# Compression matmuls with two token positions stacked in 128 rows, and six half z blocks moved into the sample attention

## The chip, the core and the metric

The kernel runs on one core of one Trainium2 chip. TensorE (PE in the profile) multiplies matrices, VectorE (DVE), ScalarE (ACT) and GpSimd (POOL) do the elementwise work, and SyncE (SP) issues nearly all DMAs. Each engine takes its instructions in program order, and engines wait for each other through semaphores. The metric is the device time of one execution in microseconds, and lower is better.

## What is computed

Two decoder layers run over 520 token columns: 512 of one prompt and 8 of eight samples with 256 cached positions each. In a layer a half-step FFN is followed by one combined projection `z = h @ w_in`, by three mixers (A sparse attention, B gated DeltaNet, C HGRN2), a merge and a second half-step FFN. The part that matters here is the compression inside A:

```python
def nsa_compress(rows, pe, w1, w2, k_gain):
    ...
    ch = rows.reshape(B, n_chunk, CMP_STRIDE, 2, NSA_KV, HEAD_DIM)
    ...
    for m in range(n_part):
        pe_m = pe[:, m * CMP_STRIDE:(m + 1) * CMP_STRIDE].transpose(1, 0, 2)[:, :, None, :]
        w1_m = w1[:, m * CMP_STRIDE:(m + 1) * CMP_STRIDE]
        hid = hid + jnp.einsum('bcrkgd,krdh->bckgh', ch + pe_m, w1_m)[:, m:m + n_blk]
    comp = jnp.einsum('bnkgh,khd->bnkgd', jax.nn.silu(hid), w2)
    ck = rms_norm(comp[:, :, 0], k_gain)
    cv = comp[:, :, 1]
```

Every 16 positions a block of 32 positions (64 dims each, for keys and values k = 0, 1 and two groups g = 0, 1) is multiplied with `w1` to 128 hidden values, summed over the 32 positions. The prompt gives 31 blocks per group and the cached pages of the samples the rest. Attention then has three branches (compressed, selected, window), for the samples and for the prompt.

## The kernel before

All tensors lie transposed, with the 520 tokens along the free dimension. A weight block of 1024 x 128 is called a tile. SP fetches each tile as fp32 into one of two `raw` buffers (`fetch`, L2047), ACT splits off its fp16 high part (`split_hi`, L2052) and POOL its low part (`split_lo`, L2056), and PE multiplies three fp16 products per 128 rows. SP's program is one list, so a fetch stands behind whatever SP has to issue ahead of it.

The z projection of a layer has tiles s = 0 to 43. Tiles 0 to 9 are the ten attention blocks (`z_block`, matmuls at L2066). ACT takes each out of PSUM (L427) and then splits the tile that is four further on; so behind block 9 ACT splits tile 13, and only after that it goes on to the squares of the q and k norms (L694), for which PE waits (L680, L106). Tiles 10 and 11 hold small weights (`z_small`), and tiles 12 onward hold the blocks zi = 10 and on.

While those blocks run, SP issues the compression's inputs between the fetches: at s = 5 it waits for h and loads one half of `w1` (L208), and for each of s = 5 to 12 a small loop loads two cached pages (`load_cmp_pages`, L211 to L213: read the page number, compute addresses, one DMA). The prompt's part of `cmpT` is written by ACT (L424, L425), beside its eviction of blocks 4 and 5.

After the norms PE runs the compression (L254): 128 matmuls in fp32 that take 64 rows each, the groups g = 0 and g = 1 in the lower and the upper half of the rows; the moving operand is every 16th column of `cmpT`, 161 or 160 columns. Then comes the sample attention (scores L303, L309, L311, compressed scores of the prompt L287, transposes L325 and L328, values L333, L335, L340), and the softmax of the compressed branch on DVE and ACT (L595 to L615). Its step `cn` must be over before the prompt's attention starts.

The prompt's attention is a pipeline of 32 "pairs" (L355 scores, L366 transposes, L392 values). In each of its first 24 steps PE also runs one half of a z block (`z_half`, 24 matmuls of 128 x 260 at L2102), for blocks zi = 10 to 21 in order, and ACT takes the half out. In steps 9 to 32 DVE also does one unit of the DeltaNet convolution (`vector_conv`, L1317 and L1319). The z blocks 22 to 25 follow.

Of the kernel before, what the change touches and what calls it, by code (L numbers as in the profile page):

```python
# [20 lines left out]
P = 128  # L21
# [45 lines left out]
RING = 6  # L67

# [47 lines left out]
def attention_plan(m):  # L116
# [6 lines left out]
    cmpT = part(5200, 2 * CMPW, 2)  # L123
    w1 = [part(10384, 32 * P, 32), blocks_of(m["mixed"][:, 4 * N:4 * N + 32 * P], 32)]
    hs = part(14480, 4 * NBLK).rearrange("p (k g n) -> p k g n", k=2, g=2)
    sqr = part(15120, 2 * N, 2)
    ckT = part(16160, NBLK)
    peb = part(16320, 2)
# [45 lines left out]
               n_v + ["ck", "qm", "g64", "sb0", "sn0", "sb1", "sn1", "sb2", "sn2", "so"]  # L174
               + ["cb", "cn"])
# [12 lines left out]
    def z_of(step):  # L188

        return 10 + step // 2, step % 2  # L190

    class Plan:
        def load(self, e, l):

            e.dma_start(winK, m["ins"]["win_k"][l].rearrange("p (b n) -> p b n", b=B)).then_inc(cached, 16)
            e.dma_start(winV, m["ins"]["win_v"][l].rearrange("p (b n) -> p b n", b=2 * B)).then_inc(cached, 16)
            e.dma_start(w1[1], m["ins"]["w1"][l, 1].rearrange("p (r n) -> p r n", r=32)).then_inc(cmp_in, 16)
# [35 lines left out]
        def tensor(self, pe, l):  # L233
# [11 lines left out]
            pe.wait_ge(cmp_in, 16 * 18 * (l + 1))  # L245
# [45 lines left out]

            v_("ck")
            v_("qm")
            s_("vrow")
            pe.wait_ge(cached, 16 * 18 * (l + 1))
            for b in range(3):
                if b < 2:
# [7 lines left out]
                    mm.then_inc(*T_.step(f"st{b}"))  # L305
                    s_(f"st{b}")
# [24 lines left out]

            s_("spt2")
# [10 lines left out]


            v_("so")
# [50 lines left out]
            for i in range(PAIRS + 5):  # L396
                if i < PAIRS:
                    scores(i)
                if i < 24:
                    m["z_half"](pe, l, *z_of(i), 0, 4)  # L400
                at = i - 3
                if 0 <= at < PAIRS:
                    if at % 8 == 0:
# [7 lines left out]
                if i < 24:  # L411
                    m["z_half"](pe, l, *z_of(i), 4, KD)

        def scalar(self, e, l):
# [6 lines left out]
            for zi in range(10):  # L421
                e.wait_ge(m["z_ready"], ZT * l + zi + 1)
                if zi in (4, 5):
                    e.activation(cmpT[:, zi - 4, 0:HALF], pair[zi % 2][:, 0, 0:HALF], ACT.Copy)  # L424
                    e.activation(cmpT[:, zi - 4, HALF:T], pair[zi % 2][:, 1, 0:T - HALF], ACT.Copy)  # L425
# [14 lines left out]
            for k in range(2):  # L440
                t_(f"hs{k}")
                e.activation(peb[:, k:k + 1], pair[2 + k][:, 0, NBLK:NBLK + 1], ACT.Copy).then_inc(*S_.step(f"peb{k}"))
                e.drain()
                for g in range(2):
                    e.activation(hs[:, k, g, :], pair[2 + k][:, g, 0:NBLK], ACT.Silu,
                                 bias=peb[:, k:k + 1]).then_inc(*S_.step(f"hs{k}{g}"))
# [9 lines left out]
            for b in range(2):  # L456
                e.activation(vrow[:, b, 0:4, :], bank(4 + b).rearrange("p (t n) -> p t n", t=4), ACT.Copy)
            e.activation(vrow[0:B, :, 4, :], bank(6)[0:B, 0:2 * P].rearrange("p (b n) -> p b n", b=2),
                         ACT.Copy).then_inc(*S_.step("vrow"))
            for b in range(3):  # L460
                if b < 2:
# [3 lines left out]
                    e.activation(stb, bank(0)[:, 0:P], ACT.Copy).then_inc(*S_.step(f"st{b}"))  # L465
                v_(f"sb{b}")
# [6 lines left out]
                if b < 2:  # L473
                    e.activation(spt[0:B, 192 * b + 128:192 * b + 192], bank(2)[0:B, 128:192],
                                 ACT.Copy).then_inc(*S_.step(f"spt{b}"))
            v_("cb")
            e.activation(pcb, scb, ACT.Exp).then_inc(*S_.step("ce"))

# [25 lines left out]
            for i in range(PAIRS + 4):  # L504
# [7 lines left out]
                if 1 <= i < 25:  # L512
                    m["D"].scalar_half(e, l, *z_of(i - 1))
                if i < PAIRS:
                    exp(i)
                if 1 <= i < 25 and z_of(i - 1)[1]:
                    tile = m["z_tile"](z_of(i - 1)[0])
# [3 lines left out]
        def pool(self, e, l):  # L521
            for i in range(PAIRS):
# [7 lines left out]
                if i < 24 and z_of(i)[1]:  # L530
                    tile = m["z_tile"](z_of(i)[0])
                    m["split_lo"](e, l * TILES + 4 + tile, tile)

        def vector(self, e, l):
# [3 lines left out]
            def s_(n):  # L538
# [4 lines left out]
            e.memset(cmpT[:, :, T + B * PAST:CMPW], 0.0)  # L543
            e.drain()
            e.tensor_copy(cmpT[0:HD, :, T + B * PAST:CMPW],
                          m["vec_of"]("pe")[0:HD, :].rearrange("p (k r) -> p k r", k=2)).then_inc(padded, 1)
# [23 lines left out]
            e.tensor_reduce(g64[0:64, :], gw, AX_X, ALU.add).then_inc(*V_.step("g64"))  # L570
            for b in range(3):
# [12 lines left out]
            t_("spv")  # L584
            for g in range(2):
                o = slice(HD * g, HD * g + HD)
                e.tensor_copy(o_a[o, :, T:N].rearrange("p c b -> p b c"),
                              bank(3)[o, 0:64].rearrange("p (b c g) -> p b c g", c=4, g=2)[:, :, :, g])
            e.drain().then_inc(*V_.step("so"))
            m["D"].vector_pads(e, l)  # L590
# [24 lines left out]
            e.tensor_tensor(p32, p32, fac[:, 32:64].unsqueeze(2).to_broadcast([P, 32, NPB]), ALU.mult).then_inc(*V_.step("cn"))  # L615

# [27 lines left out]
            for i in range(PAIRS + 4):  # L644
# [10 lines left out]
                if 9 <= i < 33:  # L655
                    m["D"].vector_conv(e, l, (i - 9) // 8, (i - 9) % 8)
# [1249 lines left out]
def hybrid_step_kernel(nc, ins, outs):  # L1906
    ctx = ExitStack()
    with ctx:
# [211 lines left out]
        def _(sp):  # L2120
# [11 lines left out]
            for l in range(L):  # L2132
# [27 lines left out]
                for s in range(44):  # L2160
# [7 lines left out]
                    if s == 5:  # L2168
                        A.load_cmp(sp, l)
                    if 5 <= s < 5 + B:  # L2170
                        A.load_cmp_pages(sp, l, PAGES * (s - 5))
                    if s == 16:
                        A.write_back(sp, l)
                        D.load(sp, l)
# [564 lines left out]
```

## Time and profile before

| | |
|---|---|
| Time, median of 3 runs | 3432.5 us (3431.77 to 3433.53) |
| The profiled execution | 3434.73 us; its span in the trace is 3432.9 us |
| PE busy | 92% of the span, mean granted clock 0.926 of full speed |
| DVE, ACT, POOL busy | 31%, 32%, 33% |
| DMA | 283.03 MB, mean 82 GB/s |

The two layers follow each other with the same program, and layer 1 stands 1699.9 us behind layer 0. "Busy" counts an engine's own instructions; a PE that is busy at half its clock counts as busy too, so the granted clock has to be read beside it. The profiled execution is 2.2 us above the median of the runs.

### The profile page before, as it was taken

What the parts mean: (1) busy time and instruction counts of PE and PEld (TensorE: products, weight loads), DVE (VectorE), ACT (ScalarE), POOL (GpSimd) and SP (SyncE); (2) the same over time, 40 slices, a digit from 0 to 9 for tenths busy, and PEclk for the clock granted to TensorE, in tenths of its full rate; (3) what the DMA queues carried; (4) which work ended last, traced back from release to release, by engine and by line L of the source; (5) the groups of instructions that cost most, each with busy time, mean ns of one, the idle gap of its engine ahead of it and who ended that gap; (6) DMA issues with size and microseconds to landing.
All of it is one profiled execution on the core that took longest, in us unless ns stands there. A gap on an engine that the chain in (4) does not pass through costs nothing.

```text
span 3432.9 us, 70214 instructions
## 1 busy us (share of the span) xinstructions
PE 3152.3 (92%) x29452; PEld 2729.0 (79%) x29452; DVE 1057.7 (31%) x1987; ACT 1091.1 (32%) x1848; POOL 1128.3 (33%) x664
## 2 busy tenths in 40 slices
PE   6999898987888998999989998989889799989998
PEld 5888797767777887888878887976578688878887
DVE  3221201444244335221132212025442434352212
ACT  3332321552223223332233323225512132233322
POOL 3443320433121332444434433114231213424434
PEclk9999986999897998999999999869998879989999
DMA  4343320200121232333334433101102303323333
GB/s 143 111 149 90 114 83 9 58 29 14 50 92 55 88 123 72 98 98 89 103 91 129 129 93 120 61 21 56 32 2 67 111 26 93 120 74 98 98 92 117
DMA packets 87638, 283.03 MB, mean 82 GB/s; under 512 B 13330, under 2 KB 26514, under 8 KB 84882
## 3 DMA queue, kind: packets, MB, share of 16 engines
q1 hardware_dynamic: 87298, 278.54, 26.3%
q8 instruction: 156, 2.56, 0.3%
q10 hardware_dynamic: 144, 1.60, 0.1%
q14 instruction: 40, 0.33, 0.0%
HBM read 265.01 MB, written 15.09 MB: 82 GB/s over the span
## 4 chain that ended last, share of the span: by engine, by line
issue 54%; PE 22%; POOL 19%; DVE 3%; ACT 1%; POOLq 1%; DMA 1%; DVEq 0%; ACTq 0%; SPq 0%
POOL w_lo L2056 18%; PE pair L2066 4%; PE pair L2102 4%; PE pair L254 2%; PE pair L355 1%; PE pair L392 1%; PE pair L366 1%; PE pair L303 1%; PE pair L340 1%; PE pair L106 1%; PE pair L680 1%; PE pair L1007 1%; PE pair L1009 0%; PE pair L917 0%; DVE arena L1416 0%
## 5 line engine op out<-in xcount | busy, mean ns | idle before, releaser
L2056 POOL TENSOR_TENSOR w_lo<-raw,w_hi 128x1024 f16<-128x1024 f32 x452 | 992.3, 2206 | 1804.8 <-ACT w_hi L2052 1804.8
L2075 PE MATMUL pair<-arena,w_hi 128*128 128x260 f16 x4096 | 696.2, 277 | 28.2 <-DVE arena L2511 16.4
L2066 PE MATMUL pair<-h_hi,w_hi 128*128 128x260 f16 x2368 | 664.8, 281 | 44.9 <-issue 28.0
L2066 PE MATMUL pair<-h_lo,w_hi 128*128 128x260 f16 x2368 | 662.1, 280 | 0.0
L2066 PE MATMUL pair<-h_hi,w_lo 128*128 128x260 f16 x2368 | 662.0, 280 | 0.0
L2052 ACT ACTIVATE w_hi<-raw 128x1024 f16<-128x1024 f32 x452 | 463.8, 1050 | 583.4 <-PE pair L2075 389.7
L2075 PE MATMUL pair<-h_hi,w_hi 128*128 128x260 f16 x2176 | 599.4, 275 | 1.4 <-ACT mixed L1764 1.4
L2075 PE MATMUL pair<-h_lo,w_hi 128*128 128x260 f16 x2176 | 599.3, 275 | 0.0
L2075 PE MATMUL pair<-h_hi,w_lo 128*128 128x260 f16 x2176 | 599.2, 275 | 0.0
L2075 PE MATMUL pair<-arena,w_lo 128*128 128x260 f16 x2048 | 566.7, 277 | 0.0
L2075 PEld LDWEIGHTS pair<-arena,w_hi 128*128 128x128 f16 x4096 | 403.0, 99 | 88.9 <-POOL w_lo L2056 26.5
L2066 PEld LDWEIGHTS pair<-h_hi,w_hi 128*128 128x128 f16 x2368 | 237.1, 100 | 86.9 <-issue 43.5
L2066 PEld LDWEIGHTS pair<-h_hi,w_lo 128*128 128x128 f16 x2368 | 235.2, 99 | 38.4
L2066 PEld LDWEIGHTS pair<-h_lo,w_hi 128*128 128x128 f16 x2368 | 237.1, 100 | 35.6
L2075 PEld LDWEIGHTS pair<-h_hi,w_hi 128*128 128x128 f16 x2176 | 214.6, 99 | 31.0 <-ACT mixed L1764 1.8
L2075 PEld LDWEIGHTS pair<-h_hi,w_lo 128*128 128x128 f16 x2176 | 213.8, 98 | 29.6
L2075 PEld LDWEIGHTS pair<-h_lo,w_hi 128*128 128x128 f16 x2176 | 213.9, 98 | 29.3
L2380 ACT ACTIVATE arena<-pair 128x260 f32<-128x260 f32 x176 | 67.3, 382 | 512.5 <-PE pair L2075 259.2
L2075 PEld LDWEIGHTS pair<-arena,w_lo 128*128 128x128 f16 x2048 | 202.4, 99 | 29.0
L2508 DVE TENSOR_TENSOR arena<-arena,pair 128x260 f32<-128x260 f32 x176 | 74.5, 423 | 488.1 <-ACT arena L2380 488.1
L2511 DVE TENSOR_TENSOR arena<-arena 128x260 f32 x176 | 132.5, 753 | 234.2 <-ACT arena L2386 234.2
L528 POOL TENSOR_SCALAR arena<-arena,gate 128x128 f32<-128x128 f32 (+3 forms) x128 | 78.5, 623 | 376.2 <-DVE arena L630 376.2
(401 smaller groups left out, 3659.6 us busy)
## 6 DMA issues: line engine op xcount, KB each, us to landing
raw<-in_w_up SPq DMA_DIRECT2D x180, 512.0 KB, 3.7
raw<-in_w_z SPq DMA_DIRECT2D x84, 512.0 KB, 3.6
raw<-in_w_dn SPq DMA_DIRECT2D x64, 512.0 KB, 3.5
raw<-in_w_mg SPq DMA_DIRECT2D x48, 512.0 KB, 3.6
raw<-in_w_dn SPq DMA_DIRECT2D x32, 384.0 KB, 3.1
raw<-in_w_wb SPq DMA_DIRECT2D x24, 512.0 KB, 3.5
raw<-in_w_out SPq DMA_DIRECT2D x16, 512.0 KB, 3.6
arena<-in_slc_pages SPq DMA_DIRECT2D x32, 128.0 KB, 3.1
```

Source lines behind the costliest of these rows:

```text
L106: mm = pe.matmul(pair[w * g:w * g + w, a, c0 - a * HALF:c1 - a * HALF], f, ident[:, c0 - SUMS[j]:c1 - SUMS[j]], start=True, stop=True)
L254: mm = pe.matmul(pair[2 + k][:, g, 0:n], w1[k][o, r, :], cmpT[o, k, r:r + 16 * (n - 1) + 1:16], start=(r == 0), stop=(r == 31))
L303: mm = pe.matmul(bank(0)[:, 64 * k + 8 * s:64 * k + 8 * s + 8], kk, qm[:, 8 * s:8 * s + 8], start=True, stop=True)
L528: e.tensor_scalar(pbuf[:, z, g, 0:w], pbuf[:, z, g, 0:w], fac[:, 2 * i + g:2 * i + g + 1], gate_tile(gate, t)[:, 8 + 8 * b + p:9 + 8 * b + ...
L2052: e.activation(w_hi[s % 4], raw[s % 2], ACT.Copy).then_inc(w_hi_done, 1)
L2056: e.tensor_tensor(w_lo[s % 4], raw[s % 2], w_hi[s % 4], ALU.subtract).then_inc(w_split, 1)
L2066: mm = pe.matmul(out, w[s % 4][:, k, :], xx[:, k, a * HALF:(a + 1) * HALF], start=(k == 0 and p == 0), stop=(k == KD - 1 and p == 2))
L2075: mm = pe.matmul(out, w[s % 4][:, kw, :], xx(kx), start=(first and i == 0 and p == 0), stop=(last and i == len(ks) - 1 and p == 2))
L2102: mm = pe.matmul(bank(6 + a)[:, 0:HALF], w[z_tile(zi) % 4][:, k, :], xx[:, k, a * HALF:(a + 1) * HALF], start=(k == 0 and p == 0), stop=(k ...
L2380: act_e.activation(sg[:, q, :], pair[q][:, 0, 0:HALF], ACT.Silu).then_inc(silu_done, 1)
L2508: dve.tensor_tensor(sg[:, q, :], sg[:, q, :], pair[q][:, 1, 0:HALF], ALU.mult).then_inc(gu_free, 1)
L2511: dve.tensor_tensor(act_lo[:, c, cols], sg[:, q:q + 1, :], act_hi[:, c, cols], ALU.subtract).then_inc(act_done, 1)
```

## The change

- Compression: `cmpT` becomes `cmp2`, in which the lower 64 rows hold the tokens and the upper 64 rows the same tokens one position on. A matmul thus takes two positions in 128 rows, and both groups side by side in its columns: 32 matmuls of 128 rows x 322 columns take the place of 128. The moving operand is still every 16th column.
- To fill `cmp2`, each page takes four DMAs of 64 rows instead of one of 128 rows, and the prompt's part comes by eight DMAs from `kvT` (the new `load_cmp`, at s = 12) instead of four instructions of ACT. Both halves of `w1` are loaded ahead of the z blocks.
- z halves: six of the 24 are cut into twelve quarters of 12 matmuls (`fill`) and put into the sample attention. The other 18 stand at pair steps 0 to 11, 13, 14, 16, 17, 19 and 20. The convolution's units move to steps 3 to 18 and 22 to 29.
- DVE does the compressed softmax ahead of the copy of the samples' output ("so"), so `cn` no longer waits for the samples' values ("spv"); PE waits for "so" at pair step 3. `D.load` moves from s = 16 to s = 18.

```diff
+HALF_AT = {step: EARLY + i for i, step in enumerate((0, 1, 2, 3, 4, 5, 6, 7, 8, 9, 10, 11, 13, 14, 16, 17, 19, 20))}
+CONV_AT = {step: i for i, step in enumerate((*range(3, 11), *range(11, 19), *range(22, 30)))}
...
+    def hidden(k):
+
+        return bank(4 + 2 * k)[:, 0:2 * (NBLK + 1)].rearrange("p (g n) -> p g n", g=2)
...
         def load_cmp(self, e, l):
 
-            e.wait_ge(m["h_done"], 8 * (3 * l + 2))
-            e.sem_inc(m["turns"], 1)
-            e.dma_start(w1[0], m["ins"]["w1"][l, 0].rearrange("p (r n) -> p r n", r=32)).then_inc(cmp_in, 16)
+            e.wait_ge(m["z_used"], ZT * l + 6)
+            for k in range(2):
+                for g in range(2):
+                    for odd in range(2):
+                        e.dma_start(cmp2[HD * odd:HD * odd + HD, k, g, 0:T - odd],
+                                    kvT[HD * g:HD * g + HD, k, odd:T]).then_inc(cmp_in, 16)
...
-                e.dma_start(cmpT[:, :, bass.DynSlice(T + P * i, P)],
-                            m["ins"]["cmp_pages"][bass.DynSlice(l * NPOOL + page, 1)]
-                            .rearrange("a p (k n) -> p (a k) n", k=2)).then_inc(cmp_in, 16)
+                rows = m["ins"]["cmp_pages"][bass.DynSlice(l * NPOOL + page, 1)].rearrange("a p (k n) -> p (a k) n", k=2)
+                for g in range(2):
+                    for odd in range(2):
+                        e.dma_start(cmp2[HD * odd:HD * odd + HD, :, g, bass.DynSlice(T - odd + P * i, P)],
+                                    rows[HD * g:HD * g + HD]).then_inc(cmp_in, 16)
...
             for k in range(2):
-                for r in range(32):
-                    for g in range(2):
-                        o = slice(HD * g, HD * g + HD)
-                        n = NBLK + (g == 0)
-                        mm = pe.matmul(pair[2 + k][:, g, 0:n], w1[k][o, r, :],
-                                       cmpT[o, k, r:r + 16 * (n - 1) + 1:16], start=(r == 0), stop=(r == 31))
+                for i in range(16):
+                    mm = pe.matmul(hidden(k), w1[:, k, i, :], cmp2[:, k, :, 2 * i:2 * i + 16 * NBLK + 1:16],
+                                   start=(i == 0), stop=(i == 15))
...
+            def fill(n):
+                for _ in range(n):
+                    q = next(quarters)
+                    m["z_half"](pe, l, *z_of(q // 2), 4 * (q % 2), 4 * (q % 2) + 4)
...
                     mm.then_inc(*T_.step(f"st{b}"))
+                    fill(1)
                     s_(f"st{b}")
...
                     mm.then_inc(*T_.step("cs"))
+                fill(2)
                 v_(f"sn{b}")
...
+            fill(1)
             s_("spt2")
...
             mm.then_inc(*T_.step("spv"))
-
-
-            v_("so")
+            fill(3)
+            assert next(quarters, None) is None
             v_("cn")
...
-                if i < 24:
-                    m["z_half"](pe, l, *z_of(i), 0, 4)
+                h = HALF_AT.get(i)
+                if h is not None:
+                    m["z_half"](pe, l, *z_of(h), 0, 4)
...
-                if 9 <= i < 33:
-                    m["D"].vector_conv(e, l, (i - 9) // 8, (i - 9) % 8)
+                u = CONV_AT.get(i)
+                if u is not None:
+                    m["D"].vector_conv(e, l, u // 8, u % 8)
...
-                    if s == 5:
-                        A.load_cmp(sp, l)
+                    if s == 4:
+                        sp.wait_ge(h_done, 8 * (3 * l + 2))
                     if 5 <= s < 5 + B:
                         A.load_cmp_pages(sp, l, PAGES * (s - 5))
+                    if s == 12:
+                        A.load_cmp(sp, l)
```

SP's program of before, at the first of the eight page loops (the L211 to L213 rows run twice, once per page):

```order
L2047 DMA raw<-in_w_z 128x1024 [waits weight_split] x6
L208 DMA arena<-in_w 128x4096 [waits h_block_done]
L211 UNCONDITIONAL_BRANCH
L211 ISA
L212 TENSOR_LOAD page_ids
L212 ISA x2
L213 ISA
L213 DMA arena<-in_cmp_pages 128x2x128
L211 REGISTER_ALU
L211 COMPARE_AND_BRANCH
L2047 DMA raw<-in_w_z 128x1024 [waits weight_split]
```

The same place after the change (L2091 is the fetch, L225 to L230 the page loop):

```order
L2091 DMA raw<-in_w_z 128x1024 [waits weight_split,h_block_done]
L225 UNCONDITIONAL_BRANCH
L225 ISA
L226 TENSOR_LOAD page_ids
L226 ISA x2
L230 ISA
L230 DMA arena<-in_cmp_pages 64x2x128
L230 ISA
L230 DMA arena<-in_cmp_pages 64x2x128
...
L225 REGISTER_ALU
L225 COMPARE_AND_BRANCH
L2091 DMA raw<-in_w_z 128x1024 [waits weight_split]
```

Each turn of the loop now holds three more pairs of one ISA and one DMA, ahead of the next fetch. At the end of the eighth loop the eight copies stand ahead of the fetches of tiles 13 to 16:

```order
L225 COMPARE_AND_BRANCH
L221 DMA arena<-arena 64x512 [waits z_block_used]
L221 DMA arena<-arena 64x511
...
L221 DMA arena<-arena 64x512
L221 DMA arena<-arena 64x511
L2091 DMA raw<-in_w_z 128x1024 [waits weight_split] x4
```

Before, that fetch came right behind the loop. On PE, the start of the sample attention before was:

```order
L303 MATMUL pair<-arena 128x8 [waits attn_scalar_step,kv_cache_loaded,attn_vector_step]
L303 MATMUL pair<-arena 128x8 x15
L309 MATMUL pair<-arena 64x8 [waits attn_scalar_step]
L311 MATMUL pair<-const,arena 64x128 x2
L287 MATMUL pair<-arena 128x31 x8
L325 MATMUL pair<-const,arena 128x64 [waits attn_vector_step]
```

After the change (L324 was L303, L331 and L333 were L309 and L311, L300 was L287; L2146 is the z half):

```order
L324 MATMUL pair<-arena 128x8 x15
L2146 MATMUL pair<-h_hi,w_hi 128x260 [waits z_first_half_used,weight_split]
L2146 MATMUL pair<-h_lo,w_hi 128x260
...
L2146 MATMUL pair<-h_hi,w_lo 128x260
L331 MATMUL pair<-arena 64x8 [waits attn_scalar_step]
L333 MATMUL pair<-const,arena 64x128 x2
L300 MATMUL pair<-arena 128x31 x8
L2146 MATMUL pair<-h_hi,w_hi 128x260
```

Twelve z matmuls moved in ahead of the wait of the first L331, and 24 more follow ahead of the wait of the first transposes.

## Rows read from the trace of the kernel before

**Rows 1.** Windows: start:end sum, then busy per engine, PEclk, DMA share, GB/s.

```profile
490.50:525.80 35.30, 35.24 (x258) 33.45 (x260) 0.00 (x0) 2.13 (x4) 0.00 (x0) 0.95 0.11 46
525.80:588.40 62.60, 49.14 (x253) 44.34 (x254) 14.06 (x39) 10.01 (x26) 0.00 (x0) 0.51 0.04 12
592.00:742.10 150.10, 138.87 (x1053) 93.62 (x1050) 82.60 (x250) 73.88 (x211) 64.50 (x76) 0.99 0.15 43
...
2225.70:2288.30 62.60, 49.14 (x253) 44.41 (x252) 14.06 (x39) 10.01 (x26) 0.00 (x0) 0.51 0.04 11
```

**Rows 2.** Timeline of SP's queue: start, duration, line, transfer, count.

```profile
415.52 0.35 SPq L208 DMA_DIRECT2D arena<-in_w  x1
...
425.48 0.34 SPq L2047 DMA_DIRECT2D raw<-in_w_z  x1
...
426.77 0.59 SPq L213 DMA_DIRECT2D arena<-in_cmp_pages  x1
428.52 0.58 SPq L213 DMA_DIRECT2D arena<-in_cmp_pages  x1
...
442.03 0.57 SPq L2047 DMA_DIRECT2D raw<-in_w_sm  x1
...
457.49 25.14 SPq L2047 DMA_DIRECT2D raw<-in_w_z  x4
```

**Rows 3.** DMA issues: transfer, count, size, median us to landing.

```profile
raw<-in_w_z SPq DMA_DIRECT2D x84, 512.0 KB, 3.6
```

**Rows 4.** Timeline of ACT: start, duration, line, operands, count, idle before.

```profile
459.04 0.60 ACT L427 ACTIVATE arena<-pair 128x520 f32<-128x520 f32 x1 [3.79 <-PE pair L2066]
...
464.38 0.60 ACT L427 ACTIVATE arena<-pair 128x520 f32<-128x520 f32 x1 [3.79 <-PE pair L2066]
464.88 1.05 ACT L2052 ACTIVATE w_hi<-raw 128x1024 f16<-128x1024 f32 x1
466.04 1.16 ACT L694 ACTIVATE arena<-arena 128x520 f32<-128x520 f32 x2
```

**Rows 5.** The chain that ended last: start, duration, engine, tile, line, count.

```profile
467.42 11.38 PE pair L680 x60
...
490.56 35.23 PE pair L254 x254
...
545.57 6.94 PE pair L303 x32
...
588.45 3.58 PE pair L2102 x16
```

**Rows 6.** Windows of L254 alone: PE, PEld busy, PEclk, DMA share, GB/s.

```profile
492.95:496.36 3.41, 3.41 (x30) 3.38 (x28) 0.50 0.61 250
496.36:499.77 3.41, 3.41 (x28) 2.76 (x28) 1.00 0.00 0
```

**Rows 7.** Timeline of PE: start, duration, line, operands, count.

```profile
738.52 3.67 PE L392 MATMUL pair<-arena 128*64 128x256 f32 x32
...
660.04 0.27 PE L2102 MATMUL pair<-h_hi,w_hi 128*128 128x260 f16 x1
660.15 0.27 PE L2102 MATMUL pair<-h_lo,w_hi 128*128 128x260 f16 x1
```

**Rows 8.** Windows of eight pair steps each, columns as in the first group.

```profile
588.40:619.80 31.40, 30.84 (x250) 23.41 (x248) 6.73 (x45) 14.52 (x51) 12.34 (x17) 0.94 0.17 50
619.80:656.00 36.20, 35.49 (x285) 25.28 (x284) 19.74 (x67) 18.92 (x58) 15.96 (x20) 1.00 0.19 60
656.00:697.50 41.50, 40.64 (x317) 28.14 (x316) 23.85 (x68) 21.37 (x58) 18.28 (x20) 1.00 0.18 53
697.50:742.10 44.60, 35.50 (x227) 19.34 (x226) 32.79 (x75) 19.95 (x48) 17.91 (x21) 0.96 0.04 13
```

**Rows 9.** Lines by form: operands, count, busy, mean ns, idle before.

```profile
L355 PE MATMUL pair<-arena 64*128 64x128 f32 x4 | 0.8, 490 | 9.8 <-DVE arena L615 9.8
...
L1319 DVE SCALAR_TENSOR_TENSOR arena<-mixed,vec,arena 128x512 f32<-128x512 f32 x36 | 26.2, 768 | 0.0
L1317 DVE TENSOR_SCALAR arena<-mixed,vec 128x512 f32<-128x512 f32 x12 | 7.4, 658 | 0.0
```

More of the change, by code:

```diff
@@ L122, in attention_plan @@
     kvT = part(4 * N, 6 * N, 6)
[L123 to L128, printed above, removed]
+    cmp2 = part(5200, 4 * CMPW).rearrange("p (k g n) -> p k g n", k=2, g=2)
+    w1 = m["mixed"][:, 4 * N:4 * N + 32 * P].rearrange("p (k i n) -> p k i n", k=2, i=16)
+    hs = part(15568, 4 * NBLK).rearrange("p (k g n) -> p k g n", k=2, g=2)
+    sqr = blocks_of(m["mixed"][:, 0:2 * N], 2)
+    ckT = part(16208, NBLK)
+    peb = part(16368, 2)
     winK = part(16640, B * PAST, B)
@@ L186, in of_pair, with z_of @@
         return i // 8, i // 4 % 2, i % 4, i % RING, P * (i // 8 + 1)
-    def z_of(step):
-        return 10 + step // 2, step % 2
+    def z_of(h):
+        return 10 + h // 2, h % 2
+    def hidden(k):
+        return bank(4 + 2 * k)[:, 0:2 * (NBLK + 1)].rearrange("p (g n) -> p g n", g=2)
     class Plan:
@@ L289, in compressed_scores @@
                 return mm
+            quarters = iter(range(2 * EARLY))
+            def fill(n):
+                for _ in range(n):
+                    q = next(quarters)
+                    m["z_half"](pe, l, *z_of(q // 2), 4 * (q % 2), 4 * (q % 2) + 4)
             v_("ck")
             v_("qm")
+            v_("g64")
             s_("vrow")
@@ L459, in scalar, with half @@
                          ACT.Copy).then_inc(*S_.step("vrow"))
+            def half(h):
+                zi, a = z_of(h)
+                m["D"].scalar_half(e, l, zi, a)
+                if a:
+                    m["split_hi"](e, l * TILES + m["z_tile"](zi), m["z_tile"](zi))
             for b in range(3):
@@ L465, in scalar @@
                     e.activation(stb, bank(0)[:, 0:P], ACT.Copy).then_inc(*S_.step(f"st{b}"))
+                    if b:
+                        half(1)
                 v_(f"sb{b}")
@@ L475, in scalar @@
                                  ACT.Copy).then_inc(*S_.step(f"spt{b}"))
+                half((0, 2, 3)[b])
             v_("cb")
             e.activation(pcb, scb, ACT.Exp).then_inc(*S_.step("ce"))
+            half(4)
+            half(5)
             def exp(i):
@@ L511, in scalar @@
                     o_copy(at // 8 - 1)
-                if 1 <= i < 25:
-                    m["D"].scalar_half(e, l, *z_of(i - 1))
+                h = HALF_AT.get(i - 1)
+                if h is not None:
+                    m["D"].scalar_half(e, l, *z_of(h))
                 if i < PAIRS:
                     exp(i)
-                if 1 <= i < 25 and z_of(i - 1)[1]:
-                    tile = m["z_tile"](z_of(i - 1)[0])
+                if h is not None and h % 2:
+                    tile = m["z_tile"](z_of(h)[0])
                     m["split_hi"](e, l * TILES + tile, tile)
@@ L521, in pool @@
         def pool(self, e, l):
+            for h in range(1, EARLY, 2):
+                tile = m["z_tile"](z_of(h)[0])
+                m["split_lo"](e, l * TILES + 4 + tile, tile)
             for i in range(PAIRS):
@@ L529, in pool @@
                                     gate_tile(gate, t)[:, 8 + 8 * b + p:9 + 8 * b + p], ALU.mult, ALU.mult).then_inc(scaled, 1)
-                if i < 24 and z_of(i)[1]:
-                    tile = m["z_tile"](z_of(i)[0])
+                h = HALF_AT.get(i)
+                if h is not None and h % 2:
+                    tile = m["z_tile"](z_of(h)[0])
                     m["split_lo"](e, l * TILES + 4 + tile, tile)
@@ L541, in vector @@
             e.wait_ge(m["const_in"], 16)
-            e.memset(cmpT[:, :, T + B * PAST:CMPW], 0.0)
+            e.memset(cmp2[:, :, :, T + B * PAST:CMPW], 0.0)
             e.drain()
-            e.tensor_copy(cmpT[0:HD, :, T + B * PAST:CMPW],
-                          m["vec_of"]("pe")[0:HD, :].rearrange("p (k r) -> p k r", k=2)).then_inc(padded, 1)
+            codes = m["vec_of"]("pe").rearrange("p (k r) -> p k r", k=2)
+            for odd in range(2):
+                o = slice(HD * odd, HD * odd + HD)
+                a = e.tensor_copy(cmp2[o, :, :, T + B * PAST:CMPW - odd],
+                                  codes[o, :, odd:32].unsqueeze(2).to_broadcast([HD, 2, 2, 32 - odd]))
+            a.then_inc(padded, 1)
             e.tensor_scalar(qg, qscale, scalar_of("qg"), HD ** -0.5, ALU.mult, ALU.mult)
@@ L583, in vector @@
                                 ALU.mult, ALU.mult).then_inc(*V_.step(f"sn{b}"))
[L584 to L590, printed above, removed]
             s32 = scb.rearrange("p (h n) -> p h n", n=NPB)
@@ L615, in vector @@
             e.tensor_tensor(p32, p32, fac[:, 32:64].unsqueeze(2).to_broadcast([P, 32, NPB]), ALU.mult).then_inc(*V_.step("cn"))
+            t_("spv")
+            for g in range(2):
+                o = slice(HD * g, HD * g + HD)
+                e.tensor_copy(o_a[o, :, T:N].rearrange("p c b -> p b c"),
+                              bank(3)[o, 0:64].rearrange("p (b c g) -> p b c g", c=4, g=2)[:, :, :, g])
+            e.drain().then_inc(*V_.step("so"))
             def score(i, g):
```

28 lines of the change are left out of this document (17 added, 11 removed).

## The prediction, written before the changed kernel ran

> **What bounds the kernel now.** I read the windows by stage first, and both layers alike: the same stage of layer 1 shows the same busy times [rows 1], so I work everything out for layer 0 and double it. The reader is to see three different limits. The compression (490.5 to 525.8) is all PE, at 0.95 of the clock. The sample attention (525.8 to 588.4) lasts 62.6 us with PE busy for 49.14, but at a granted clock of 0.51, the lower level (1.2 GHz). The pairs (592 to 742.1) run at the upper level, and PE is busy for 138.87 of 150.1 us. Next the chain of work that ended last, which goes through PE without a break from the norms' sums (L680) through L254 and the sample attention to the first z half [rows 5]. So what makes these stages shorter, or delays their start, shows in the end almost one to one. Then SP's queue and ACT around 457 to 466: the last attention block is taken out at 464.38, ACT splits one more tile at 464.88, and the squares start at 466.04 [rows 4]. That tile (13) was fetched at 457.49 [rows 2] and takes 3.6 us to land [rows 3], so it was there at 461.1, 3.8 us before ACT wanted it. That slack is what I look at first.
>
> **SP's queue.** After the change each turn of a page loop issues four DMAs instead of one, and the loops still stand between the fetches. A page DMA occupies the queue for 0.59 us and the next comes 1.75 us behind it [rows 2]; the other 1.16 us go to the seven small instructions that the order shows in a turn, 0.17 us each. From the fetch at 425.48 a step takes 1.29 us to the first page, 1.75 to the second, 0.58 for that one and about 0.2 to leave the loop: 3.82 us, below the 5.34 us that lie between two evictions [rows 4]. The change adds six DMAs with one small instruction each: 6 x (0.59 + 0.17) = 4.56, so 8.38 us per step, above 5.34. SP now falls behind. It starts when h is done, at 415.52 (the place of L208 [rows 2]); eight steps end at 415.52 + 67.0 = 482.5, and the eight copies from `kvT`, which are as plain as the z fetch (0.35 each, with a gap 0.4), end at 485.7. Only then is tile 13 fetched: it lands at 489.3, is split by 490.4 (1.05), and the squares start at 490.5 instead of 466.04: **+24.4 us** per layer. Nothing covers this: behind the squares stand the norms' sums, and behind those the compression and the sample attention, all on the chain. The tiles ahead of it are fetched later too: tile 9 at 449.0, which lands at 452.6, still ahead of block 9 (block 8 is taken out at 459.04 [rows 4]); tiles 10 to 12 come late, but inside this delay. The four ACT instructions that go save nothing, since ACT waits 3.79 us ahead of each eviction [rows 4].
>
> The unknown is what a DMA of 64 rows costs to issue; no row shows one. The two kinds of DMA with two dimensions cost 0.59 and 0.57, although the second has four times as many pieces, and those with one cost 0.35 [rows 2]. So I take 0.59, by form. Lower bound: 0.35 and nothing for the small instruction, a step of 5.9 us, the squares at 470.8, +4.8. Upper bound: half of a turn's other 1.16 comes with each DMA, 10.8 us per step, +44.
>
> The Trainium skill (DMA: Bandwidth & Descriptors, section Rules for kernel authors) advises against two transfers to disjoint halves of the partitions and for a single one over all 128, since both use the same engines. It speaks against this edit, but for a reason that is no term of mine: no row of before shows two such halves, and the cost I count is the issue time.
>
> **The compression.** L254 takes 35.23 us [rows 5] for 128 matmuls, each recorded twice (256, of which 254 have a record): 0.138 us per record, 0.86 ns per column of the 160.5. In L392, which reads without a stride and whose 64-column halves lie side by side, 32 matmuls of 256 columns take 3.67 us [rows 7]: 0.45 ns per column. So the strided stream takes 1.9 times as long per column. The question is whether the two halves of 64 rows already run side by side, each at 1.71 ns, or one after the other. The windows of L254 decide it: at a clock of 0.50 as many records start (30 in 3.41 us) as at 1.00 (28) [rows 6]. What is limited by PE's own passes would run at half the rate there, as the z halves do: 16 matmuls in 3.58 us at the lower level, 0.224 each [rows 5], against 0.11 at the upper [rows 7]. So it is the reading of every 16th fp32 column that sets the pace, in each half by itself. After the change the stride is the same: 64 records of 322 columns at 1.71 ns are 35.2 us. I put it at **0**. If the halves run one after the other, 64 x 322 x 0.86 ns = 17.7 us, **-17.5** per layer; that is a rival.
>
> The Trainium skill (SBUF — State Buffer, section Door 1, the note on cachelines) says that SBUF is read in lines of 16 bytes and needs two hits per line for its full rate. Every 16th fp32 column hits each line once, before and after, so by this rule stacking gains nothing, where by the count of matmuls it would halve the stage. The trace agrees with the rule: 30 and 28 records at the two clocks.
>
> **The sample attention.** Of its 13.5 us of PE idle, 9.8 lie ahead of L355, behind the compressed softmax [rows 9]. That softmax no longer waits for the samples' values, and runs beside the value matmuls (6.94 us for each 32 of that kind [rows 5]) and three quarters: -9.8. Of the other 3.7 the quarters cover about half: -1.8. The fills themselves: a half is 24 matmuls, 5.37 us at the lower level and 2.66 at the upper. All at the lower level: 62.6 - 9.8 - 1.8 + 6 x 5.37 = 83.2, +20.6. All at the upper level, with the sample's own 49.1 us of PE work halved and 1.9 of waits: 24.6 + 16.0 + 1.9 = 42.5, -20.1. Where between? At 588.45 the clock rose after 3.58 us of dense z matmuls, 16 of them, at the lower level [rows 5]. So I let the three double fills pay 16 matmuls at 0.224 and 8 at 0.111, 4.5 us each; the triple one 16 and 20, 5.8; two of the single quarters stay at the lower level, 2.7 each, and the third, close behind a double fill, is at the upper, 1.3: 25.9 in all. Sample work directly behind a long fill runs at the upper level: two of the four groups of 32 (L303, L340), 3.5 us saved each. Sum: 62.6 - 9.8 - 1.8 + 25.9 - 7.0 = 69.9, **+7.3**.
>
> **The pairs.** Steps 12, 15, 18, 21, 22 and 23 lose their half, at most 6 x 2.66 = 16.0. What is left in such a step is DVE's work: in the second window DVE is busy 19.74 / 8 = 2.5 us per step and in the third 23.85 / 8 = 3.0, where the steps last 4.5 and 5.2 [rows 8]. The second window's two steps save 2.05 each, the third's four 2.2 each: 12.9. The convolution units (1.5 x 0.768 + 0.5 x 0.658 = 1.5 us each [rows 9]) move into steps 3 to 8, where DVE is busy for 6.73 of 31.4, and two leave the last window, where DVE is busy for 32.79 of 44.6 [rows 8]; I count nothing for that, and up to -3 as a bound. The pairs also start behind the triple fill at the upper clock: 16 x 0.113 = 1.8. Together **-14.7**, between -10 and -17.7.
>
> **The sum** per layer: 24.4 + 0 + 7.3 - 14.7 = +17.0, twice that +34. Against the profiled execution's 3434.7 us that is 3468.7; it stands 2.2 us above the median of the runs, so I predict **3466 us**. A change below 0.2% (about 7 us) can't be told from none here.
>
> **The rivals.**
> - *SP keeps up.* A DMA of 64 rows costs 0.35 to 0.40 with all that belongs to it. Then the delay is 4.8 to 7.2 us and the sum -2.6 to -0.2 per layer, 3427 to 3432. For it: such a DMA has 128 pieces, as a plain one has. Against it: the row of 0.57 with more pieces of smaller size.
> - *Stacking halves the compression.* 17.0 - 17.5 = -0.5 per layer, 3431. Against it: the equal rate at both clocks.
> - *The fills hold the clock up through the whole sample attention*, on the other side of my forecast: -20.1 instead of +7.3 gives -10.4 per layer, **3412**. It decides from the point where the stage is 17.0 us shorter than I say, at 52.9. For it: four of seven fills are as long as the stretch that raised the clock at 588.45. Against it: in the groups of 32 sample matmuls, 0.22 us each, the clock stayed at 0.51 through 62 us with PE busy for 49.
> - *The clock never rises there.* +20.6 instead of +7.3, and the pairs start at the lower level again (+1.8): +32 per layer, 3497.
> - Two of the first three together: 3372 to 3397.
>
> **How the numbers follow.** The main case (SP late, stacking worth nothing, the clock mixed) has 0.63, with its own range 3440 to 3494 by the bounds of its terms, without their far ends; SP keeps up 0.11 and stacking halves 0.08, both within 0.2%; clock up 0.06, faster; clock never up 0.07, slower; two together 0.05, faster. Faster: 0.06 + 0.05 = 0.11. Same: 0.11 + 0.08 = 0.19. Slower: 0.63 + 0.07 = 0.70. The range 3426 to 3494 leaves out the faster cases, the slow clock and the ends of the main case, just under 2 in 10 with what of the main case lies beyond.
>
> **What would show it.** SP's page DMAs in groups of four, 0.76 us apart, and the fetch of tile 13 near 486 instead of 457; PE idle for about 24 us ahead of the norms' sums; 64 records of the stacked matmul in about 35 us; PE's clock in the sample attention between 0.51 and 1.0 with fills; pairs of about 139 us. The prediction is wrong if the page DMAs stand at 0.4 us or less, if the squares don't wait for tile 13's split, or if the stacked compression takes 18 us.

## Result, and the profile after

The changed kernel takes 3491.74 us (median of 4 runs, 3486.07 to 3495.7) where the kernel before takes 3432.27 us (median of 4, 3431.77 to 3433.53): a ratio of 1.0171, with a 95% interval of 1.0156 to 1.0185. It is 59 us slower. Its profiled execution took 3495.7 us, the longest of the four, with a span of 3493.9: 61.0 us above the span of before, 30.5 per layer.

First SP's queue in the changed kernel, layer 0 (timeline: start, duration, line, transfer, count):

```profile
183.53 11.82 SPq L207 DMA_DIRECT2D mixed<-in_w  x4
195.71 2.34 SPq L2091 DMA_DIRECT2D raw<-in_w_up  x1
...
425.15 0.33 SPq L2091 DMA_DIRECT2D raw<-in_w_z  x1
426.48 7.53 SPq L230 DMA_DIRECT2D arena<-in_cmp_pages  x8
434.22 0.42 SPq L2091 DMA_DIRECT2D raw<-in_w_z  x1
...
489.02 6.89 SPq L230 DMA_DIRECT2D arena<-in_cmp_pages  x8
496.13 5.07 SPq L221 DMA_DIRECT2D arena<-arena  x8
501.24 7.51 SPq L2091 DMA_DIRECT2D raw<-in_w_z  x3
```

The steps begin at 425.15 and the last ends at 496.13: 8.87 us each on the mean (the shortest 8.47, the longest 9.96), and tile 13 is fetched at 501.24 where it was fetched at 457.49 [rows 2]. Of these 43.8 us, 9.7 are not the page loops': the stage ahead, the FFN, ends that much later here (the table below). The chain that ended last shows what hangs on the fetch:

```profile
496.13 0.59 SPq L221
...
501.24 3.88 DMA raw<-in_w_z
505.14 1.06 ACT w_hi L2096
506.23 0.08 issue
506.31 0.65 ACT mixed L738
506.95 0.14 issue
507.09 12.95 PE pair L724 x60
...
531.44 34.88 PE pair L267 x64
...
577.05 2.61 PE pair L2146 x12
...
582.39 5.31 PE pair L2146 x24
...
588.69 4.36 PE pair L324 x32
```

Read from the top: the first of the eight copies, the fetch, split, squares, the norms' sums (L724), the stacked compression (L267: 64 records instead of 256, and the same 35 us as the row of L254 [rows 5]), and then the z fills (L2146) between the sample's score groups (L324, in the kernel before 6.94 us [rows 5]).

The windows of the stages, layer 0 and the two last ones of layer 1 (columns as in [rows 1]):

```profile
416.10:507.10 91.00, 61.97 (x601) 50.85 (x601) 9.57 (x17) 20.31 (x28) 19.98 (x10) 0.86 0.38 108
507.10:531.40 24.30, 22.39 (x204) 22.22 (x204) 5.06 (x7) 6.95 (x12) 5.50 (x3) 0.60 0.15 44
531.40:566.30 34.90, 34.86 (x66) 13.75 (x68) 0.00 (x0) 2.13 (x4) 0.00 (x0) 0.95 0.17 61
566.30:630.70 64.40, 62.03 (x394) 50.86 (x394) 14.53 (x39) 13.60 (x35) 4.49 (x2) 0.68 0.06 20
630.70:772.70 142.00, 129.18 (x930) 83.49 (x930) 88.85 (x254) 70.53 (x206) 60.73 (x74) 0.96 0.12 38
2303.80:2365.20 61.40, 59.03 (x395) 49.63 (x394) 14.52 (x39) 13.61 (x35) 4.49 (x2) 0.72 0.07 21
2365.20:2503.30 138.10, 124.61 (x930) 81.87 (x930) 89.00 (x254) 70.55 (x206) 60.74 (x74) 1.00 0.13 39
```

In the first, the z stage, PE is busy for 62 of 91 us, 29 us of waiting. The kernel before had 1.4 there:

```profile
406.40:467.40 61.00, 59.56 (x601) 50.07 (x601) 9.16 (x16) 21.56 (x32) 20.55 (x10) 0.96 0.44 135
```
In the sample attention the clock is now 0.68 and 0.72 instead of 0.51, and the idle time fell from 13.5 to 2.4 us.

One more stage moved, the FFN ahead of all this. SP's queue there and one window, in the kernel before:

```profile
181.79 0.43 SPq L197 DMA_DIRECT2D mixed<-in_w  x1
186.86 35.17 SPq L2047 DMA_DIRECT2D raw<-in_w_up  x8
...
200.00:210.00 10.00, 10.00 (x92) 8.81 (x91) 2.58 (x5) 4.40 (x6) 6.40 (x3) 1.00 0.43 118
```

The windows in the changed kernel:

```profile
190.00:200.00 10.00, 10.00 (x92) 8.80 (x91) 1.19 (x3) 1.08 (x3) 0.70 (x1) 1.00 1.19 192
200.00:210.00 10.00, 6.15 (x56) 5.18 (x53) 1.13 (x2) 3.05 (x6) 3.24 (x2) 0.96 0.61 138
210.00:220.00 10.00, 8.61 (x58) 6.74 (x59) 3.46 (x3) 4.04 (x6) 5.40 (x3) 0.70 0.54 165
```

SP stands for 11.82 us at the four DMAs of `w1` (183.53), the next FFN tile is fetched at 195.71 instead of 186.86, and PE runs dry at 200 to 220. The four do not cost the same: the first occupies the queue for 0.69 us, the others for 2.90, 4.99 and 3.11. The bytes are not more than before: L197 loaded 2 MB here too, one half of a `w1` that was stored twice, once for each half of the rows.

The table gives, for every kernel of this study, the time between the first PE instructions of neighbouring stages in the profiled execution, layer 0 / layer 1, in us: FFN (layer start to the first z block), z (to the norms), norms (to the compression), compression with the sample attention (to the first pair), pairs (to z block 22), and the rest of the layer.

| | FFN | z | norms | compr. + sample | pairs | rest | span |
|---|---|---|---|---|---|---|---|
| before | 406.4 / 374.2 | 61.0 / 61.0 | 23.2 / 23.2 | 97.1 / 97.1 | 154.5 / 154.4 | 990.0 / 990.9 | 3432.9 |
| changed | 416.1 / 382.0 | 91.0 / 91.6 | 24.3 / 24.0 | 99.3 / 96.0 | 142.0 / 138.1 | 998.8 / 990.6 | 3493.9 |
| spread_only | 405.7 / 373.5 | 61.0 / 61.0 | 19.9 / 19.9 | 91.7 / 95.4 | 141.9 / 137.4 | 995.1 / 990.9 | 3393.4 |
| stack_only | 414.3 / 382.6 | 91.4 / 91.3 | 23.5 / 24.0 | 93.3 / 92.8 | 154.0 / 154.8 | 995.1 / 987.4 | 3504.4 |
| w1_two_dmas | 407.8 / 373.3 | 91.0 / 93.2 | 24.4 / 24.2 | 99.7 / 99.3 | 140.1 / 138.1 | 996.7 / 991.0 | 3478.9 |
| pages_two_dmas | 416.6 / 383.3 | 66.3 / 67.5 | 24.0 / 23.5 | 96.0 / 91.4 | 140.1 / 144.1 | 996.7 / 992.4 | 3441.9 |
| softmax_only | 406.4 / 374.3 | 61.0 / 61.0 | 19.9 / 23.2 | 84.0 / 83.4 | 156.4 / 154.4 | 993.2 / 987.4 | 3404.6 |
| both_two_dmas | 406.4 / 373.5 | 67.5 / 67.8 | 23.4 / 23.3 | 94.5 / 91.5 | 142.0 / 138.1 | 995.5 / 987.7 | 3411.1 |
| before_contig | 407.0 / 373.6 | 61.0 / 61.0 | 21.6 / 19.9 | 76.4 / 76.4 | 155.4 / 155.4 | 996.5 / 992.0 | 3396.2 |
| after_contig | 418.4 / 381.9 | 91.2 / 92.8 | 24.3 / 23.4 | 78.7 / 74.1 | 142.0 / 144.2 | 999.0 / 995.6 | 3465.5 |
| spread_planes | 406.1 / 373.5 | 61.0 / 61.0 | 23.2 / 19.9 | 78.9 / 77.4 | 142.3 / 142.0 | 995.0 / 990.7 | 3371.0 |

The rest of a layer, which none of these kernels changes, lies between 987 and 999 us, and the norms between 19.9 and 24.4: so much single profiled executions differ, and the timed medians below are the better measure of a whole kernel.

### The profile page after: what moved, and what is told of

Same layout as the page of the kernel before. It is cut to its first block, busy times and chain, and to the rows that moved or that the text cites. A ratio compares the mean times of both kernels' runs of the same rounds, so it can differ in the third digit from the quotient of the medians.

```text
span 3493.9 us, 69748 instructions
## 1 busy us (share of the span) xinstructions
PE 3160.1 (90%) x29068; PEld 2685.3 (77%) x29068; DVE 1073.6 (31%) x1989; ACT 1088.1 (31%) x1840; POOL 1129.5 (32%) x664
## 4 chain that ended last, share of the span: by engine, by line
issue 54%; POOL 18%; PE 17%; DVE 4%; SPq 4%; ACT 1%; DMA 1%; POOLq 1%; DVEq 1%; ACTq 0%
POOL w_lo L2100 18%; PE pair L2146 4%; SPq L230 3%; PE pair L267 2%; PE pair L2110 1%; PE pair L378 1%; PE pair L389 1%; PE pair L415 1%; PE pair L724 1%; PE pair L109 1%; PE pair L364 1%; PE pair L1051 1%; PE pair L324 1%; PE pair L1053 1%; DVE arena L668 0%
## 5 line engine op out<-in xcount | busy, mean ns | idle before, releaser
L2528 DVE TENSOR_TENSOR arena<-arena 128x520 f32<-128x520 f32 x56 | 111.0, 1982 | 114.6 <-ACT arena L2417 113.7
```

The source lines that it names most:

```text
L2528: dve.tensor_tensor(sq_sum, sq_sum, sq[:, j, :], ALU.add)
```

## Experiments

The theory is that SP's issuing is the loss, for pages, copies and `w1`, while the stacked compression gains nothing and the spreading gains. The first rival was that the z halves in the sample attention cost what they save; further rivals stand with the runs. Each kernel is compared with the kernel before on the same chip. The medians of the kernel before lie between 3428.75 and 3432.27 us on these chips, so a few microseconds between two of the experiments say little.

**spread_only** takes the kernel before and only the spreading. Its edit, cut to the core:

```diff
-                if i < 24:
-                    m["z_half"](pe, l, *z_of(i), 0, 4)
+                h = HALF_AT.get(i)
+                if h is not None:
+                    m["z_half"](pe, l, *z_of(h), 0, 4)
...
+                fill(2)
                 v_(f"sn{b}")
...
-            v_("so")
+            fill(3)
             v_("cn")
```

> Only the spreading: compression, w1 and pages as before; the six half z blocks in the sample attention, the 18 others, the convolution steps and the compressed softmax ahead of the samples' copy as in the change. Theory (the loss is SP's issuing alone, for pages, copies and w1): the sample attention stays within 2 us of before, the pairs get about 14 us shorter per layer, no delay ahead of the norms: about 3432 - 2 x 13.4 = 3405 us. Rival (the z halves in the sample attention cost what they save, since they run at the lower clock there): 3430 to 3440 us.

Measured: 3406.23 us, a ratio of 0.9926 (0.9906 to 0.9947). The z stage is at 61.0, as before. The rival falls. The expectation was right in the pairs (12.6 and 17.0 us shorter) but not in the sample attention, which was to stay within 2 us and got 5.4 and 1.7 shorter with the compression.

**stack_only** is the other part alone: the compression, the pages, the copies and `w1` of the change, everything else as before.

```diff
+            if s == 12:
+                A.load_cmp(sp, l)
...
-            for r in range(32):
-                for g in range(2):
...
+            for i in range(16):
+                mm = pe.matmul(hidden(k), w1[:, k, i, :], cmp2[:, k, :, 2 * i:2 * i + 16 * NBLK + 1:16],
+                               start=(i == 0), stop=(i == 15))
```

> Only the stacking, with its page DMAs, copies and w1 DMAs; z halves, convolution and softmax in the order of before. Theory: per layer w1 costs 8.7 us in the FFN, the pages and copies 30 us ahead of the norms, the norms 1 us more, the compression nothing: about 3432 + 2 x 39.6 = 3511 us. Rival (part of the delay comes from the moved z halves and their fetches): 3470 to 3490 us.

Measured: 3516.02 us, a ratio of 1.0251 (1.0227 to 1.0275). The z stage lasts 91.4 and 91.3 us, the FFN 8 us more: the whole loss is here, and it does not need the moved z halves. The two parts add up: 85 us lost by the stacking and 25 gained by the spreading leave 60, and the change measured 59. What the expectation missed is 4 us per layer of the compression with the sample attention (93.3 and 92.8 instead of 97.1), against a total that came out higher; both are of the size by which single executions differ.

**w1_two_dmas** is the changed kernel with `w1` laid out in HBM as in its buffer.

```diff
             for k in range(2):
-                for odd in range(2):
-                    o = slice(HD * odd, HD * odd + HD)
-                    e.dma_start(w1[o, k], m["ins"]["w1"][l, k, o].rearrange("p (i s n) -> p s i n", s=2, i=16)[:, odd]) \
-                        .then_inc(cmp_in, 16)
+                e.dma_start(w1[:, k], m["ins"]["w1"][l, k].rearrange("p (i n) -> p i n", i=16)).then_inc(cmp_in, 16)
```

> The changed kernel with w1 laid out in HBM in the order of its buffer, so that two DMAs of 128 rows with 8 KB each load it instead of four of 64 rows with pieces of 512 bytes. Theory (SP stood 12 us at these four, and the FFN's weights came late): the FFN gets 8.7 us shorter per layer: 3492 - 17 = about 3475 us. Rival (the loss in the FFN is the memory traffic of 2 MB more ahead of z, however it is issued): 3488 to 3494 us.

Measured: 3474.12 us, a ratio of 1.0110 (1.0079 to 1.0141), 18 us below the changed kernel. SP's timeline now has, for the same bytes,

```profile
182.91 0.91 SPq L205 DMA_DIRECT2D mixed<-in_w  x2
187.99 2.61 SPq L2088 DMA_DIRECT2D raw<-in_w_up  x2
```

0.91 us in place of 11.82, and the FFN takes 407.8 and 373.3 us again. So the loss there was how these 2 MB were issued, in four DMAs over 64 rows with pieces of 512 bytes, and not the 2 MB. The rival had no ground to begin with, since the kernel before loads 2 MB there as well. The number of DMAs, the rows and the size of the pieces change together in this run; which of them makes the queue stand is not shown.

**pages_two_dmas** halves the page DMAs with the same bytes, by another layout of the pages in HBM.

```diff
-                rows = m["ins"]["cmp_pages"][bass.DynSlice(l * NPOOL + page, 1)].rearrange("a p (k n) -> p (a k) n", k=2)
-                for g in range(2):
-                    for odd in range(2):
-                        e.dma_start(cmp2[HD * odd:HD * odd + HD, :, g, bass.DynSlice(T - odd + P * i, P)],
-                                    rows[HD * g:HD * g + HD]).then_inc(cmp_in, 16)
+                rows = m["ins"]["cmp_pages"][bass.DynSlice(l * NPOOL + page, 1)].rearrange("a p (k n) -> p (a k) n", k=4)
+                for odd in range(2):
+                    e.dma_start(cmp4[HD * odd:HD * odd + HD, :, bass.DynSlice(T - odd + P * i, P)],
+                                rows).then_inc(cmp_in, 16)
```

> The changed kernel with the cached pages laid out in HBM so that two DMAs of 64 rows x 4 x 128 load a page instead of four of 64 x 2 x 128; same bytes. Theory (the delay is the number of DMAs that SP issues): steps of 5.5 us instead of 8.9, tile 13 fetched 27 us earlier: 3492 - 54 = about 3438 us. Rival (the issue time goes by pieces or bytes, so that a DMA of twice the pieces costs twice as much): 3485 to 3494 us.

Measured: 3441.87 us, a ratio of 1.0031 (1.0013 to 1.0049), 50 us below the changed kernel. SP's queue in it:

```profile
432.59 3.84 SPq L230 DMA_DIRECT2D arena<-in_cmp_pages  x4
436.65 0.43 SPq L2091 DMA_DIRECT2D raw<-in_w_z  x1
438.03 3.83 SPq L230 DMA_DIRECT2D arena<-in_cmp_pages  x4
442.08 0.43 SPq L2091 DMA_DIRECT2D raw<-in_w_z  x1
...
470.97 5.42 SPq L222 DMA_DIRECT2D arena<-arena  x8
476.44 23.22 SPq L2091 DMA_DIRECT2D raw<-in_w_z  x4
```

A step takes 5.43 us where nothing lengthens it (436.65 to 442.08) and 5.67 on the mean of the eight, above the 5.34 of a z block, and tile 13 is fetched at 476.44 instead of 501.24. A page DMA with twice the pieces occupies the queue for 0.58 us (median) where the others take 0.56, so for the pages the number of DMAs decides, each with its small instruction.

**both_two_dmas** joins the two edits above.

```diff
+                e.dma_start(w1[:, k], m["ins"]["w1"][l, k].rearrange("p (i n) -> p i n", i=16)).then_inc(cmp_in, 16)
...
+                    e.dma_start(cmp4[HD * odd:HD * odd + HD, :, bass.DynSlice(T - odd + P * i, P)],
+                                rows).then_inc(cmp_in, 16)
```

> The changed kernel with both layouts in HBM: two DMAs for w1 and two DMAs per page. Theory (the two delays of SP's queue add up and are all that the stacking costs): the 17 to 18 us of the one and the 50 of the other: about 3492 - 67 = 3425 us, still above the spreading alone (3406) by the eight copies and the longer page steps. Rival (one delay hides in the other): 3435 to 3442 us.

Measured: 3428.17 us, a ratio of 0.9992 (0.9979 to 1.0006): 64 of the 67 us, so the delays add up within the noise. What is left of them is 6.5 and 6.8 us in z; the chain there still goes through the page loops (5.71 us per step on the mean), the copies (5.59 us) and the fetch of tile 13. Even so the kernel is only as fast as the kernel before: what is left of the stacking's cost uses up what the spreading gains.

**softmax_only** takes from the spreading only the order on DVE and where PE waits for the samples' output.

```diff
-            v_("so")
             v_("cn")
...
+                    if at == 0:
+                        v_("so")
```

> The kernel before with one part of the change: DVE does the compressed softmax ahead of the copy of the samples' output, and PE waits for that copy only at pair step 3. No z half moves, the convolution stays. Theory (the softmax is hidden beside the samples' value matmuls): the 9.8 us of PE idle ahead of the first pair go, some 9.5 us per layer: about 3431 - 19 = 3412 us, so that the z halves in the sample attention bring only the rest, some 6 us in all. Rival (DVE or ACT are held up elsewhere by then, or the first pairs wait for the copy instead): 3425 to 3431 us.

Measured: 3409.66 us, a ratio of 0.9941 (0.9924 to 0.9958). The idle time ahead of the first scores is gone; in lines by form the row of [rows 9] has become

```profile
L352 PE MATMUL pair<-arena 64*128 64x128 f32 x4 | 0.8, 498 | 0.0
```

So most of the spreading's gain is this reordering. By the table the six z halves, with the convolution moved, then take 8 to 12 us in the sample attention (91.7 and 95.4 against 84.0 and 83.4) and save 14.5 to 17 in the pairs; the two medians, 3409.66 and 3406.23, are from different chips, and the intervals of their ratios overlap, so a gain by the moved halves is not shown.

**before_contig** and **after_contig** read the compression's moving operand as consecutive columns, so other columns are multiplied than the reference's.

```diff
-                                       cmpT[o, k, r:r + 16 * (n - 1) + 1:16], start=(r == 0), stop=(r == 31))
+                                       cmpT[o, k, r:r + n], start=(r == 0), stop=(r == 31))
...
-                    mm = pe.matmul(hidden(k), w1[:, k, i, :], cmp2[:, k, :, 2 * i:2 * i + 16 * NBLK + 1:16],
+                    mm = pe.matmul(hidden(k), w1[:, k, i, :], cmp2[:, k, :, 2 * i:2 * i + NBLK + 1],
```

> The kernel before with the compression's moving operand read as consecutive columns instead of every 16th, so other columns are multiplied; all else as it is. Theory (the read of every 16th fp32 column sets the pace): L254 falls from 35.2 us to about 18.5 per layer, by the 0.45 ns per column of L392, and the time to about 3400 us. Rival (TensorE's own passes set the pace): L254 stays at 35 us.

> The changed kernel with the same consecutive columns in the stacked compression. Theory: 64 records of 322 columns fall from 34.9 us to 9.3 us if a 128-row record takes 0.45 ns per column, or to 18.5 us if it takes 0.90 (then the two halves of 64 rows ran side by side at no loss, and stacking gains nothing even without the stride). Rival (own passes set the pace): 35 us.

Measured: 3398.01 and 3467.3 us, one execution each. The chain in before_contig, and then in after_contig:

```profile
489.56 17.77 PE pair L254 x252
```

```profile
533.79 17.59 PE pair L267 x64
```

Half the time with either shape. Consecutive columns need 17.77 us in 128 matmuls of 64 rows, two side by side, and 17.59 us in 32 matmuls of 128 rows x 322 columns, 0.85 ns per column. In the trace of the kernel before, the matmuls of the two halves (161 and 160 columns) also start some 0.03 us apart, one such pair every 0.27 us. So the two halves already ran side by side at no loss, and stacking gains nothing with the stride or without it; only the stride costs.

**spread_planes** turns that into a kernel with the reference's result: spread_only, with the compression's input in 16 planes, one per position modulo 16, so that every matmul reads consecutive columns. DVE fills the planes while the z blocks run.

```diff
-                                       cmpT[o, k, r:r + 16 * (n - 1) + 1:16], start=(r == 0), stop=(r == 31))
+                                       cmpD[o, k, r % 16, r // 16:r // 16 + n], start=(r == 0), stop=(r == 31))
...
+                    for k in range(2):
+                        e.tensor_copy(cmpD[:, k, :, 0:T // 16], kvT[:, k, 0:T].rearrange("p (c r) -> p r c", r=16))
+                e.wait_ge(paged[h], 16 * 8 * (l + 1))
+                c = T // 16 + 64 * h
+                for k in range(2):
+                    e.tensor_copy(cmpD[:, k, :, c:c + 64], staged[h][:, k, :].rearrange("p (c r) -> p r c", r=16))
```

> The spreading alone, with the compression of before (64 rows, 128 matmuls) reading consecutive columns: pages land in two staging areas, and DVE copies pages and prompt, while the z blocks run, into a layout with one plane per position modulo 16; the four ACT copies of the prompt go. Theory (the stride alone sets the pace of the compression, and DVE's some 10 us of copies hide in the z blocks, where it is busy for 11 of 63 us): L254 takes 17.8 us as with consecutive columns, 17.5 us less per layer: 3406 - 35 = about 3371 us. Rival (DVE's copies come late and hold up the squares or the compression by 5 us or more per layer): 3380 to 3406 us.

Measured: 3368.94 us, a ratio of 0.9812 (0.9790 to 0.9833), faster than both kernels. The copies are short (lines by form on DVE, 404 to 500), and the z stage stays at 61.0:

```profile
L591 DVE COPY arena<-mixed 128x1024 f32<-128x1024 f32 x2 | 2.0, 1042 | 13.5 <-DMA mixed<-in_cmp_pages 13.5
L591 DVE COPY arena<-arena 128x1024 f32<-128x1024 f32 x2 | 2.0, 1031 | 20.6 <-DMA arena<-in_cmp_pages 20.6
...
L587 DVE COPY arena<-arena 128x512 f32<-128x512 f32 x2 | 1.1, 602 | 5.2 <-ACT arena L445 5.2
```

5.1 us in all per layer, half of what the expectation put down. The compression in its chain:

```profile
490.24 17.82 PE pair L262 x253
```

That is the 17.8 us of the consecutive columns, now with the columns that the reference multiplies.

## Why the prediction was right in kind and short in size

It forecast slower, with SP's queue as the cause, and +33 us; measured are +59, 2 us inside the upper end of its range. That it is inside is in part luck: one term was missing and one too small, and the sample attention, which came out 6 us per layer better than forecast, made up for much of it. By its own terms, each against the table, per layer (mean of the two):

- **SP's queue ahead of the norms: +24.4 forecast, +30.3 measured.** The mechanism held link by link (pages, copies, tile 13, split, squares), and pages_two_dmas takes most of it away. Too small were the step, 8.87 instead of 8.38 us, and the copies: the prediction called them as plain as a z fetch, 0.4 us each, and they took 0.64 (5.07 for eight). Eight steps and eight copies make 5.8 of the 5.9 us. The shortest steps, 8.47, are near the forecast; what lengthens the others is not shown. A copy occupies the queue for 0.59 us, like a page DMA with its two pieces per row; it differs from a z fetch in its 64 rows and in reading SBUF, and no run separates these two.
- **`w1`: no term, +8.7 measured.** This is the step that failed. The prediction counted the added DMAs of pages and copies and passed over the four that load `w1` in the FFN, though they too are of another shape; w1_two_dmas shows that they alone cost the 8.3 to 8.7 us. Its 0.59 us per DMA would not have found the size: the first of the four took 0.69, but the four together 11.82.
- **Compression: 0 forecast, -0.4 measured** (34.88 against 35.23). The reading that the stride sets the pace is shown by the two kernels with consecutive columns. The Trainium skill (SBUF — State Buffer, section Door 1, the note on cachelines) says that a line needs at least two hits for the full rate. The runs agree, and put the price at a factor of 2.0 for every 16th fp32 column (35.23 against 17.77 us).
- **Sample attention: +7.3 forecast, +2.6 and -0.4 measured** (64.4 and 61.4 us, against 61.8 to the first pair).

  In layer 0 of the chain the fills took 2.61, 5.31, 2.61, 5.24, 2.77, 1.44 and 6.27, together 26.25 against 25.9. That this sum fits is luck: each double fill was to pay 16 matmuls at the lower level and 8 at the upper, 4.5 us, but two ran at the lower level to the end and the third at the upper, and in layer 1 the seven took 22.71.

  The term failed in the sample's own PE work, 62.03 - 26.25 = 35.8 us, and 36.2 with the first scores, where 49.14 stood before: 12.9 less instead of the 7.0 that was put down for two groups. Of these, 4.2 us come ahead of the first fill and are not the fills' doing: the granted clock stayed at 1.00 for 8.1 us behind the compression, in the kernel before for 1.3, so the work ahead of the first group of 32 took 3.48 us instead of 5.65, and this group 4.91 instead of 6.98. Why the clock fell later is not shown. The two groups that stand behind a double and a single fill took 4.36 instead of 6.94, the last one 6.92, and the small matmuls in between give the rest. For the whole stage the granted clock was 0.68 and 0.72 instead of 0.51.
- **Pairs: -14.7 forecast, -12.5 and -16.3 measured.**
- **Norms and the rest: no term, +1.0 and +4.3.** The norms' granted clock was 0.60 and 0.61 instead of 0.63. The rest is +8.8 in layer 0 and -0.3 in layer 1; no kernel here changes it, and it differs by as much between other kernels' executions, and the four times of the changed kernel lie 10 us apart. I take it as scatter, which is argued and not shown.

The rivals: SP does not keep up (eight page DMAs in 6.89 us), stacking halves nothing, and the clock neither stays up nor stays down in the sample attention.

## What to carry to other kernels

Before DMAs are multiplied on a queue that also fetches weights, add up the queue's issue time per step against the pace of the consumer, for every DMA of the edit and by its shape in rows and pieces, in whatever stage it stands. The time of a lone DMA is a lower bound: four of one shape took 0.69, 2.90, 4.99 and 3.11 us here. Before matmuls are packed into fuller rows, ask what limits them: a rate that did not change when the clock halved pointed to the operand's access here, and the layout was the remedy, not the packing. A reordering that takes a chain off the end of a stage can bring more than the work moved to fill the gaps.

## What the runs showed of the hardware

- Strided reads: 35.2 us with every 16th fp32 column, 17.8 us with consecutive ones, the same for 64-row halves side by side and for 128 rows. DVE's copies with the same stride took 1.03 us for 1024 columns, 1.0 ns per column.
- Issue time on SP: 0.59 us for a plain DMA of 64 rows with 2 KB each from SBUF to SBUF (the copy at 496.13), where one of 128 rows with 4 KB from HBM takes 0.35 [rows 2]; 11.82 us for four DMAs of 64 x 16 pieces of 512 bytes, where two of 128 rows with 8 KB take 0.91.
- The same norms, with the same instructions ahead of them, took 19.9 or 23.2 us in the two layers of one execution (softmax_only), at a mean granted clock of 0.74 and 0.63.
